# One block of modulation factors moved from TensorE to GpSimd and ScalarE

## The edit

Mod 5, the second half of the feed-forward's scale, is no longer made on TensorE. Its weights are laid out as those of the VectorE mods. GpSimd multiplies each of four blocks of 1024 elements per partition by each of the two rows of `c`: the first product of a block goes to a small room (`vr[:, 0:4, 0:256]`), the second over the weights themselves. ScalarE then runs each product through an identity activation with an accumulated sum, two after each of units 25 to 28. The room is free for the next block only after its sum. VectorE adds the bias at unit 32. Slot 1 of the ring counts as used when all eight sums are done. One semaphore (`krTs_made`, `krTs_evac`) is folded into another.

```diff
--- before.py
+++ after.py
@@ -117,11 +117,13 @@
 
 ROW_MODS = (2, 4, 6, 7, 8)
 ROW_MODS_EARLY = 2
-PE_MODS = (0, 1, 3, 5)
+PE_MODS = (0, 1, 3)
+POOL_MOD = 5
+POOL_SUM_AT = {25 + n: range(2 * n, 2 * n + 2) for n in range(HK)}
 LATE_MODS = (10, 9, 11, 12, 13)
 LATE_ROOMS = (0, 1, 2, 0, 1)
-MOD_AFTER = {13: 3, 23: 5}
-TURN_AFTER = {15: 3, 25: 5}
+MOD_AFTER = {13: 3}
+TURN_AFTER = {15: 3}
 ROW_SUMS = 2 * HK
 ROW_AT = {first + n: (r, range(2 * n, 2 * n + 2)) for r, first in ((0, 9), (1, 17), (2, 29), (4, 36)) for n in range(ROW_SUMS // 2)}
 ROW_AT.update({34 + n: (3, range(4 * n, 4 * n + 4)) for n in range(2)})
@@ -425,14 +427,14 @@
          shift_ready, shift_made, kv_added, z_own_raw,
          z_hi_done, z_lo_done, mod_mm, mrow_ready, mod_turned, mod_done, w_hi_done, w_lo_done, ka_done, kv_done, kv_evac,
          k5_cleared, k_ready, kr_ready, z_own_done, own_made, own_evac, g_exp, gate_done, kT_made, kT_evac, krT_made,
-         krT_evac, krTs_made, krTs_evac, swapped, qr_done, q_done, s1_done, ret_scored, ret_masked, ret_out,
+         krT_evac, pool_made, pool_summed, swapped, qr_done, q_done, s1_done, ret_scored, ret_masked, ret_out,
          ret_made, ret_evac, st_made, st_ready, sts_ready, mu_made, dev_done, dev2_done, var_made, var_done, var_root, ret_mix, ss_scored,
          ss_top, ss_exp, ss_prob, scored, topped, exped, normed, turned, turn_evac, pv_made, pv_evac, os_mix, wo_made, wo_added,
          sq_done, sq_totaled, x_ss_made, n_v_done, n_root, z2_done, z2_done_act, h_made, h_scaled, h_relu, h_done, w2_made, w2_added, y_scaled, y_done, y_done_act) = (sem(n) for n in (
              "c_ready", "cleared", "squared", "summed", "ss_made", "v_ready", "root_done", "inv_ready", "inv_moved", "sc_mm", "sc_row",
              "sc_turned", "sc_ready", "shift_ready", "shift_made", "kv_added", "z_own_raw", "z_hi_done", "z_lo_done", "mod_mm", "mrow_ready", "mod_turned", "mod_done", "w_hi_done",
              "w_lo_done", "ka_done", "kv_done", "kv_evac", "k5_cleared", "k_ready", "kr_ready", "z_own_done", "own_made", "own_evac",
-             "g_exp", "gate_done", "kT_made", "kT_evac", "krT_made", "krT_evac", "krTs_made", "krTs_evac", "swapped", "qr_done",
+             "g_exp", "gate_done", "kT_made", "kT_evac", "krT_made", "krT_evac", "pool_made", "pool_summed", "swapped", "qr_done",
              "q_done", "s1_done", "ret_scored", "ret_masked", "ret_out", "ret_made", "ret_evac",
              "st_made", "st_ready", "sts_ready", "mu_made", "dev_done", "dev2_done", "var_made", "var_done", "var_root", "ret_mix",
              "ss_scored", "ss_top", "ss_exp", "ss_prob", "scored", "topped", "exped", "normed", "turned", "turn_evac", "pv_made",
@@ -488,6 +490,8 @@
             sp.dma_start(pack, io["pack"]).then_inc(pack_in, 16)
 
             def mod_used(m):
+                if m == POOL_MOD:
+                    return pool_summed, ROW_SUMS
                 return (mod_sum_done, ROW_MODS.index(m) + 1) if m in ROW_MODS else (mod_mm, PE_MODS.index(m) + 1)
 
             def load_mod(m):
@@ -582,6 +586,17 @@
             pool.wait_ge(z_lo_done, K)
             pool.wait_ge(squared, K)
             pool.memset(k_tok[:, AT - 1, :], 0.0).then_inc(k5_cleared, 1)
+            pool.wait_ge(mod_in[POOL_MOD % 2], 16 * (POOL_MOD // 2) + 16)
+            pool.wait_ge(c_row_in, 32)
+            pool.wait_ge(mod_sum_done, ROW_MODS_EARLY)
+            for j in range(ROW_SUMS):
+                b, i = divmod(j, 2)
+                w = slot[POOL_MOD % 2][:, b * D:(b + 1) * D].rearrange("p (t n) -> p t n", n=SUB)
+                if i:
+                    pool.wait_ge(pool_made, j)
+                elif b:
+                    pool.wait_ge(pool_summed, j - 1)
+                pool.tensor_tensor(w if i else vr[:, 0:HK, 0:SUB], w, c_rows[i], ALU.mult).then_inc(pool_made, 1)
             pool.wait_ge(kv_done, FIRST_UNIT[6])
             pool.dma_start(causal.rearrange("p t q -> p (t q)"), io["causal"]).then_inc(tabs_in, 16)
             pool.dma_start(bias, io["bias"]).then_inc(tabs_in, 16)
@@ -732,6 +747,14 @@
                     mod_row(1)
                 if u in MOD_AFTER:
                     mod_row(MOD_AFTER[u])
+                if u in POOL_SUM_AT:
+                    act.wait_ge(mod_done, len(PE_MODS))
+                    for j in POOL_SUM_AT[u]:
+                        b, i = divmod(j, 2)
+                        w = slot[POOL_MOD % 2][:, b * D:(b + 1) * D].rearrange("p (t n) -> p t n", n=SUB)
+                        product = w if i else vr[:, 0:HK, 0:SUB]
+                        act.wait_ge(pool_made, j + 1)
+                        act.activation(product, product, ACT.Identity, accum_out=red[:, b, i:i + 1]).then_inc(pool_summed, 1)
                 if u == UNITS.index((2, 5)):
                     for k in range(K):
                         split_high(3, k)
@@ -753,8 +776,8 @@
             for a in range(RPAIRS):
                 act.wait_ge(krT_made, a + 1)
                 act.copy(krT[:, a, :], flat[:, KRT_BANKS[a] * BANK:(KRT_BANKS[a] + 2) * BANK]).then_inc(krT_evac, 1)
-            act.wait_ge(krTs_made, 1)
-            act.copy(krT_s.rearrange("p a n -> p (a n)"), ps[:, 2, 0:RPAIRS * DS]).then_inc(krTs_evac, 1)
+            act.wait_ge(krT_made, RPAIRS + 1)
+            act.copy(krT_s.rearrange("p a n -> p (a n)"), ps[:, 2, 0:RPAIRS * DS]).then_inc(krT_evac, 1)
             act.wait_ge(own_made, 3)
             act.copy(q_raw[:, 2:4, :], ps[:, 3, 0:2 * ROWS]).then_inc(own_evac, 1)
             act.wait_ge(mod_sum_done, len(ROW_MODS))
@@ -1086,6 +1109,9 @@
                     dve.tensor_copy(inv_row, inv_r[:, RT + 1:]).then_inc(inv_moved, 1)
                 if u - 1 in TURN_AFTER:
                     finish_mod(TURN_AFTER[u - 1])
+                if u == 32:
+                    dve.wait_ge(pool_summed, ROW_SUMS)
+                    with_bias(POOL_MOD, red).then_inc(mod_done, 1)
                 for v in (5, 6):
                     if u == FIRST_UNIT[v] + 6:
                         sum_sample(v)
@@ -1533,7 +1559,7 @@
             pe.wait_ge(mrow_ready, len(PE_MODS))
             own(raw_sub(len(SUBS)), 0, 6)
             pe.wait_ge(q_in, 16)
-            pe.wait_ge(mod_done, len(PE_MODS))
+            pe.wait_ge(mod_done, len(PE_MODS) + 1)
             own(chunk(1, HALF), 0, 7)
             pe.wait_ge(kv_evac, len(UNITS))
             pe.wait_ge(kv_added, len(SUBS))
@@ -1546,7 +1572,7 @@
                 mm.then_inc(krT_made, 1)
             for a in range(RPAIRS):
                 mm = pe.transpose(ps[:, 2, a * DS:(a + 1) * DS], kr_s[:, a * P:(a + 1) * P], ident[0:DS, 0:DS])
-            mm.then_inc(krTs_made, 1)
+            mm.then_inc(krT_made, 1)
             own(chunk(1, HALF), 2, 3)
             pe.wait_ge(g_in, 16)
             pe.wait_ge(krT_evac, RPAIRS)
@@ -1554,7 +1580,7 @@
 
             pe.wait_ge(swap_in, 32)
             pe.wait_ge(own_evac, 3)
-            pe.wait_ge(krTs_evac, 1)
+            pe.wait_ge(krT_evac, RPAIRS + 1)
             for n, (swap, src) in enumerate(((swap_r, qr_raw), (swap_a, q_raw[:, 0:2, :]), (swap_a, q_raw[:, 2:4, :]))):
                 pe.matmul(ps[:, n, 0:2 * ROWS], swap, src.rearrange("p a n -> p (a n)"), start=True,
                           stop=True).then_inc(swapped, 1)
@@ -1846,7 +1872,7 @@
         w, at = (w_ada, ADA_COLUMN[m]) if m in ADA_COLUMN else (a["w_ada_f"], ADA_F_COLUMN[m])
         w = w[:, at * D + h * HALF:at * D + (h + 1) * HALF]
 
-        weights.append(w.reshape(K, P, HK, P).transpose(3, 2, 1, 0) if n in ROW_MODS + LATE_MODS else by_block(w))
+        weights.append(w.reshape(K, P, HK, P).transpose(3, 2, 1, 0) if n in ROW_MODS + LATE_MODS + (POOL_MOD,) else by_block(w))
     shared["w_mod"] = np.stack([w.reshape(P, -1) for w in weights])
     rows = [b_ada[ADA_COLUMN[m] * D:][:D] if m in ADA_COLUMN else a["b_ada_f"][ADA_F_COLUMN[m] * D:][:D] for m in range(8)]
     picks = np.zeros((P, 3 + DS), np.float32)
```

## The computation

```python
def _adaln(c, w, b, n):
    mod = jnp.dot(jax.nn.silu(c), w) + b          # c: (batch, 1024), w: (1024, n*1024)
    return jnp.split(mod[:, None, :], n, axis=-1)

sh_a, sc_a, g_a, sh_f, sc_f, g_f = _adaln(c, w_ada, b_ada, 6)
z = _rms(x) * (1 + sc_a) + sh_a
qa, ka, va, qr, kr, vr, gr = _project(z, w_in, pos)
...                                               # dilated attention, retention
x = x + g_a * jnp.dot(mix, w_out)
x = x + g_f * _mlp(_rms(x) * (1 + sc_f) + sh_f, w_ff1, w_ff2)
sh, sc = _adaln(c, w_ada_f, b_ada_f, 2)           # final norm
return (_rms(x) * (1 + sc) + sh), ...             # and new keys, values, retention state
```

## Where the time went without the edit

| what | us |
|---|---|
| time before, median of 3 runs (range) | 401.43 (400.48 to 402.11) |
| the profiled execution's own time | 401.89 |
| its span on the slowest core | 400.1 |
| spans of the eight cores | 394.7 to 400.1 |
| TensorE matmul busy (share of the span) | 386.8 (97%) |
| VectorE busy | 256.0 (64%) |
| ScalarE busy | 125.5 (31%) |
| GpSimd busy | 15.3 (4%) |
| share of the chain that ended last, TensorE | 89% |

### One profiled run, no edit

The page is one execution under the profiler, slowest core; times in us unless marked ns, Lnnn a source line. Parts: engine busy times, 40 slices in busy tenths (PEclk is TensorE's granted clock), DMA queues, the critical chain, the costliest instruction groups (busy, mean ns, idle before and its releaser), DMA issues.

```text
span 400.1 us, 7987 instructions; the slowest of 8 cores (394.7 to 400.1 us)
## 1 busy us (share of the span) xinstructions
PE 386.8 (97%) x3326; PEld 348.6 (87%) x3326; DVE 256.0 (64%) x600; ACT 125.5 (31%) x297; POOL 15.3 (4%) x33
## 2 busy tenths in 40 slices
PE   7999999999999999999999999999999999999991
PEld 6667768878979899999999667899999999999991
DVE  1566741889999999921039489258799935738314
ACT  2465562144141411141240267431523321000002
POOL 1000020000000000303000001100000000000000
PEclk9899989999999999999999999999999999999997
DMA  6999999389149038762996375998999999999201
GB/s 168 245 320 327 345 325 304 142 328 321 74 148 355 25 105 305 259 227 102 296 359 253 114 274 231 341 316 265 333 333 348 315 336 344 344 339 330 113 0 57
DMA packets 11972, 100.65 MB, mean 252 GB/s; under 512 B 1616, under 2 KB 1760, under 8 KB 6560
## 3 DMA queue, kind: packets, MB, share of 16 engines
q1 hardware_dynamic: 9936, 89.16, 65.9%
q0 software_dynamic: 2000, 10.99, 7.9%
HBM read 98.76 MB, written 1.38 MB: 250 GB/s over the span
## 4 chain that ended last, share of the span: by engine, by line
PE 89%; DMA 5%; DVE 3%; ACT 1%; issue 0%; SPq 0%; DVEq 0%
PE ps L1453 27%; PE ps L1775 15%; PE ps L1813 15%; PE ps L1478 6%; PE ps L1528 5%; PE ps L1768 4%; DMA ring<-in_w_scale 3%; DMA ring<-in_w_ka 2%; PE ps L1600 2%; PE ps L1385 2%; PE ps L1678 2%; PE ps L1433 2%; PE ps L1689 1%; PE ps L1662 1%; PE ps L1588 1%; PE ps L1444 1%
## 5 line engine op out<-in xcount | busy, mean ns | idle before, releaser
L1453 PE MATMUL ps<-w_parts,z_hi 128*128 128x256 f32 (+3 forms) x588 | 109.1, 287 | 0.0
L1453 PEld LDWEIGHTS ps<-w_parts,z_hi 128*128 128x128 f32 (+1 forms) x588 | 90.3, 186 | 6.0 <-issue 2.9
L1453 PE MATMUL ps<-w_parts,z_lo 128*128 128x256 f32 (+3 forms) x294 | 83.6, 284 | 0.0
L1453 PEld LDWEIGHTS ps<-w_parts,z_lo 128*128 128x128 f32 (+1 forms) x294 | 54.8, 186 | 0.4
L1775 PE MATMUL ps<-mid,ring 128*128 128x138 f32 x384 | 46.9, 280 | 0.0
L1775 PEld LDWEIGHTS ps<-mid,ring 128*128 128x128 f32 x384 | 46.0, 189 | 0.0
L1813 PE MATMUL ps<-mid,ring 128*128 128x136 f32 x384 | 45.0, 279 | 0.0
L1813 PEld LDWEIGHTS ps<-mid,ring 128*128 128x128 f32 x384 | 44.7, 190 | 0.0
L932 DVE CUSTOM_DVE_ANT_1 tmp<-ring,vr_room 128x1024 f32<-128x1024 f32 x24 | 29.3, 1223 | 1.0 <-DVE mod L914 0.3
L1478 PE MATMUL ps<-w_parts,z_hi 128*128 128x512 f32 x84 | 24.9, 430 | 1.6 <-DVE z_hi L958 1.0
L689 ACT ACTIVATE xr<-ps,stat 128x256 f32<-128x256 f32 (+3 forms) x26 | 13.3, 520 | 40.6 <-PE ps L1453 40.6
(11 more groups left out here) (245 smaller groups left out, 555.2 us busy)
## 6 DMA issues: line engine op xcount, KB each, us to landing
ring<-in_w_ff SPq DMA_DIRECT2D x12, 2048.0 KB, 12.0
ring<-in_w_mod SPq DMA_DIRECT2D x9, 2048.0 KB, 10.0
late<-in_w_ff SPq DMA_DIRECT2D x4, 2048.0 KB, 14.2
ring<-in_w_kv SPq DMA_DIRECT2D x5, 1024.0 KB, 8.7
xr<-in_xT SPq DMA_DIRECT2D x8, 516.0 KB, 11.6
ring<-in_w_scale SPq DMA_DIRECT2D x8, 512.0 KB, 10.5
ring<-in_w_out SPq DMA_DIRECT2D x2, 2048.0 KB, 13.1
mid<-in_w_mod SPq DMA_DIRECT2D x2, 2048.0 KB, 12.7
```

The source lines that it names most:

```text
L1453: mm = pe.matmul(out, z[:, k, cols], w, start=(k == 0 and n == 0), stop=(k == K - 1 and n == 2))
```

## On the chip

The edit cost 4.9% of the run time.

| | us |
|---|---|
| after, median | 421.48 |
| before, beside it, median | 400.96 |
| ratio, 95% interval | 1.0491 (1.0466 to 1.0515) |
| span of the slowest core, profiled | 419.5 (before 400.1) |

One of the four runs of the kernel after took 470.54 us at a lowered TensorE clock, and every run of the last two experiments, the kernel before among them, had a lowered clock too, so those two are compared only with the kernel before timed beside them.

The account below looks back on a forecast made before the run. TensorE was taken to bound the stage; the 2.2 us gain would be lost to late loads and 1.2 us more, or 4.2 us with 2.6 us products. Likeliest 404.0 us, range 399.2 to 408.0.

Parts of the forecast that it names:

- slower: Whole kernel: likeliest 404.0 us; chance 0.46 of slower by over 0.5%, 0.30 within 0.5%, 0.24 faster by over 0.5%.
- late weight loads: Mod 7 and sub-block 6, waiting for the last sum, land near 143 us; the split starts 7.4 us late.
- The change takes 2.2 us: TensorE's chain that ended last: mod 5's products, 1.75 us, and its turn, 0.44 us, leave it, a gain.
- A product takes 2.1 us: GpSimd, 1024 elements with two inputs: 2.1 us estimated; 2.6 if GpSimd and VectorE hold each other up.
- the last sum: ScalarE's eighth sum, after six successive GpSimd products following the first sum: ends at 132.5 us.
- The slack ends at unit 45: TensorE's unit 45, at 172.9 us, needs the bank released at unit 40, near 173.7 instead of 166.3.
- the longer products: GpSimd products of 2.6 us, if it and VectorE hold each other up: 4.2 us more in all.

Follow-up runs that it names:

- the last two experiments: Changed kernel with fills for products, sub-block 6 issued before mod 7: 418.69 us; with eight-element fills, slot 1 released once mod 5 landed: 417.25; kernel before: 419.38.

## Review

### Why the prediction had the direction right and the size wrong

The main cause: GpSimd's eight products, 2.40 to 2.86 us each, held up VectorE's instructions that read two inputs from SBUF. Fourteen of them took 23.2 us (113.38 to 136.56) instead of 5.7 (113.22 to 118.94), VectorE stayed about 17.4 us late, and TensorE waits for VectorE at the end of the stage. With eight such products, whose result nobody read, simply added to the kernel before, the same instructions took 23.1 us and the kernel 422.07 us against 401.24; that is the whole loss.

That the forecast said "slower" was partly luck: the wait that it named (late weight loads) did not limit the changed kernel, and the one that did was put at nothing. Step by step:

- The change takes 2.2 us (mod 5's products and its turn) out of TensorE's chain. The work did go, but behind a late VectorE it is worth nothing: TensorE stood still for 7.5 us ahead of 138.90 and for 8.9 us ahead of 185.96.
- A product takes 2.1 us, or 2.6 us if GpSimd and VectorE hold each other up. The length was nearly right (about 2.5 us, always beside VectorE's work), and the last sum ended near 136 us, not 132.5. Here the step failed that cost most: the prediction charged the contention to GpSimd alone, as 3 us more. The other half, VectorE's own instructions standing still while a product runs, made VectorE 17.4 us late; the sum put it at nothing, although VectorE was busy 18.1 us of 18.5 there before (115.5 to 134 us). The Trainium skill's page "GPSIMD Engine Reference", section Key points, says that GpSimd shares its SBUF interfaces with VectorE and contends with VectorE instructions that have two SBUF inputs. The trace agrees, with 2.6 us for an instruction of 0.42.
- Late loads delay the split (ScalarE and VectorE cutting the weights of sub-block 6 into high and low parts) by 7.4 us. The mechanism is there and was under-sized: the prediction reckoned 10.0 us, the landing time of one 2 MB load, for mod 7 and for sub-block 6 behind it. With fills of equal length in place of the products, VectorE kept its pace and the kernel still took 414.27 us: sub-block 6 was issued at 132.7 us and reached its split 13.7 us later, and with that load issued ahead of mod 7 the wait in front of the split was gone. Even with fills of eight elements, which take GpSimd 0.1 us each, the kernel took 411.53 us: the slowest core waited 6.7 us for that load, and some 5 us of its loss, behind the units, stay unexplained (3.35 us of them are one stop of TensorE that no other core had). In the changed kernel this is hidden, since VectorE was later still: the split began at 147.8 us, no longer after the load but after VectorE had freed ScalarE. Six of the eight cores did not wait for the load there, the other two for 1.30 and 0.45 us.
- The slack ends at unit 45 (a unit is one tile's products in the projection), at 172.9 us, when TensorE needs the PSUM bank that ScalarE frees at 166.3. Wrong wait: the spread of a shift after unit 43 (two small products on TensorE) waits for VectorE directly, which must first have read the shift before it out of the same PSUM bank. Before, VectorE was done at 168.48 and TensorE came at 169.06 us, so the slack was 0.6 us, not 6.6. Nearly every microsecond that VectorE loses ahead of it is lost to the kernel.
- The granted clock was left out. Right after TensorE's stop of 8.9 us it was 0.50 from 186.0 to 191.4 us (1.2 of 2.4 GHz), where it was 1.00 before. The two spread steps and the last five units took 18.0 us (185.96 to 204.00) instead of 15.4 (169.06 to 184.43), 2.7 us more.

The sum that the traces show is 17.4 us of VectorE, less the 0.6 us of slack, plus 2.7 us of clock: 19.5 us, against 19.6 at the end of the units and 20.5 us in the medians. The prediction's sum came to 1.2 us, or 4.2 with the longer products. Of the 18.4 us between 1.2 and 19.6, about 10 are VectorE's lateness (17.4 us instead of the 7.4 reckoned through the loads), 6 the slack and 2.7 the clock.

### What to carry to other kernels

Before work goes to an idle GpSimd, look at what VectorE does at that moment: if it is busy with instructions that read two inputs from SBUF, and GpSimd's read SBUF too, GpSimd's time can be paid in VectorE's time nearly one for one (17.4 us for 20.2 us of products here). Then follow the slack of the engine that is held up to the first wait on it, not to the first full buffer: a wait in TensorE's stream with 0.6 us of slack decided here, and the stop behind it cost another 2.7 us at half the clock. And a consumer that frees a buffer later moves every load behind it in the same queue: with fills of equal length in place of the products, a load that did not need the buffer was waited for 13 us.

### What the hardware showed that I had not expected

- While GpSimd worked through products, a VectorE instruction with two SBUF inputs took about as long as one GpSimd instruction: 2.6 us beside products of 2.5 us, 1.25 us beside copies of 1.12 us, instead of its own 0.42 us. Copies with one input did it too (sixteen of them, 414.43 us against 401.24).
- Fills did not: beside GpSimd's fills the VectorE instructions kept their 0.42 us.
- It isn't always VectorE that waits. Beside the copies, a series of eight scalar-tensor-tensor instructions kept its 3.23 us, and four tensor-tensor instructions behind it their 1.41 us, though others of that form had waited; one GpSimd copy took 5.45 us instead of 1.12. What decides who waits was not tried.
